# Later norm transposes, a later load of two x tiles and sixteen buffers for the last unit in a two-layer PEER decoder

**Profile.** How to read it: one execution, slowest core, us unless ns; L and a number is a source line. 1 busy time by engine, 2 the same in 40 slices (tenths; PEclk the granted TensorE clock), 3 DMA queues, 4 the chain that set the end, 5 groups by cost and what they waited for, 6 DMA issues and landing times.

```text
span 3072.0 us, 30851 instructions
## 1 busy us (share of the span) xinstructions
PE 2209.2 (72%) x9168; PEld 1015.1 (33%) x9168; DVE 2331.2 (76%) x5659; ACT 632.3 (21%) x2156; POOL 1970.0 (64%) x2114
## 2 busy tenths in 40 slices
PE   8949888987777666656644664676577777777777
PEld 6635343553222243323321332343222222222211
DVE  2377877788777789778977888789877767777774
ACT  2322231322011122212310322132211101110111
POOL 1036666667776676576667766666677666767675
PEclk9979999999999977678776887777899999999999
DMA  8879999999999999999999999999999999999998
GB/s 278 266 273 399 408 390 408 383 386 397 406 409 406 392 403 387 385 400 377 392 399 410 409 383 394 390 385 394 368 409 410 409 411 410 410 410 409 407 406 340
DMA packets 373268, 1191.01 MB, mean 388 GB/s; under 512 B 36720, under 2 KB 94576, under 8 KB 370544
## 3 DMA queue, kind: packets, MB, share of 16 engines
q0 software_dynamic: 294912, 1073.87, 89.0%
q1 hardware_dynamic: 78192, 115.17, 11.0%
HBM read 1173.69 MB, written 27.00 MB: 391 GB/s over the span
## 4 chain that ended last, share of the span: by engine, by line
DMA 29%; DVE 27%; PE 19%; POOL 13%; issue 11%; ACT 1%; SPq 0%; DVEq 0%; POOLq 0%; ACTq 0%
DMA u_ring<-in_peer_u,expert 16%; DMA v_ring<-in_peer_v,row_expert 12%; DVE u_ring L1512 10%; POOL u_ring L565 6%; POOL v_ring L565 6%; PE qk_bank L901 4%; PE acc L1112 4%; PE acc L1129 3%; PE vo_bank L908 2%; DVE h L1520 1%; DVE h L1365 1%; DVE x_cur L1508 1%; PE vo_bank L1043 1%; DVE rest L1446 1%; DVE half_idx L1448 1%
## 5 line engine op out<-in xcount | busy, mean ns | idle before, releaser
L1512 DVE CUSTOM_DVE_ANT_0 u_ring<-u_ring,x_cur 128x1024 f32<-128x1024 f32 x1024 | 1226.2, 1218 | 430.9 <-DMA u_ring<-in_peer_u,expert 416.2
L565 POOL DMA_INDIRECT v_ring<-in_peer_v,row_expert x1024 | 977.3, 954 | 600.3 <-issue 261.9
L565 POOL DMA_INDIRECT u_ring<-in_peer_u,expert x1024 | 975.1, 952 | 347.2 <-issue 290.3
L1112 PE MATMUL acc<-v_ring,weight 128*32 128x512 f32 x2496 | 951.8, 638 | 275.1 <-DMA v_ring<-in_peer_v,row_expert 240.6
L1112 PEld LDWEIGHTS acc<-v_ring,weight 128*32 128x32 f32 x2496 | 208.1, 113 | 930.9 <-DMA v_ring<-in_peer_v,row_expert 548.2
L1129 PE MATMUL acc<-v_ring,weight 128*32 128x512 f32 x1600 | 288.0, 856 | 276.3 <-DMA v_ring<-in_peer_v,row_expert 267.7
L901 PE MATMUL qk_bank<-xT,peer_w 128*128 128x256 f32 x992 | 228.4, 386 | 0.0
L758 ACT ACTIVATE weight<-row_mask,row_coef 128x32 f32<-128x32 f32 x1024 | 224.0, 307 | 2.2
L741 ACT ACTIVATE gelu_exp<-g 128x16 f32<-128x16 f32 x64 | 13.8, 216 | 986.6 <-DVE g L1529 986.6
L901 PEld LDWEIGHTS qk_bank<-xT,peer_w 128*128 128x128 f32 x992 | 187.5, 193 | 44.7 <-issue 20.6
L1129 PEld LDWEIGHTS acc<-v_ring,weight 128*32 128x32 f32 x1600 | 58.4, 139 | 430.0 <-issue 423.7
(11 more groups left out here) (212 smaller groups left out, 2579.7 us busy)
## 6 DMA issues: line engine op xcount, KB each, us to landing
peer_w<-peer_laid SPq DMA_DIRECT2D x20, 1152.0 KB, 8.3
u_ring<-in_peer_u,expert POOLq DMA_INDIRECT x1024, 12.0
v_ring<-in_peer_v,row_expert POOLq DMA_INDIRECT x1024, 12.0
peer_laid<-in_peer_w_query SPq DMA_DIRECT2D x10, 1024.0 KB, 7.4
peer_w<-in_peer_w_query SPq DMA_DIRECT2D x8, 1024.0 KB, 16.8
wo<-in_sb_w_o SPq DMA_DIRECT2D x15, 512.0 KB
wo<-in_sw_w_o SPq DMA_DIRECT2D x30, 256.0 KB, 8.1
w_queries<-in_sw_w_qkv SPq DMA_DIRECT2D x3, 2048.0 KB, 38.8
```

The lines of the kernel that those rows point to most:

```text
L565: pool.indirect_dma_start(ring[:, slot, :], None, table.rearrange("l e d -> (l e) d"), bass.IndirectOffsetOnAxis(ap=rows, axis=0), element ...
L1112: ins = pe.matmul(acc[c][g * GROUP_ROWS:(g + 1) * GROUP_ROWS, :], weight[:, octet_of(k), :], v_ring[:, k % SLOTS, c * BANK:(c + 1) * BANK] ...
L1512: dve.tensor_tensor_reduce(row, row, x_cur[:], 1.0, 0.0, ALU.mult, ALU.add, hid[:, n % 2, k:k + 1]).then_inc(u_slots_free, 1)
```

**Starting point.**

- median of 3 runs: 3070.13 us (3065.82 to 3076.53)
- profiled execution, its own time: 3073.89 us
- its span: 3072.0 us
- granted TensorE clock, mean: 0.879
- busy: PE, DVE, ACT, POOL: 72%, 76%, 21%, 64%
- DMA: 1191.01 MB, mean 388 GB/s
- queue of the gathers: 89.0% of 16 engines
- queue of all other transfers: 11.0%

**Computes.**

```python
def reference(x, ...):
    h = x
    for i in range(2):
        h = h + (stick_breaking_attention if i == 0 else sliding_window_attention)(rmsnorm(h, ...), ...)
        h = h + peer(rmsnorm(h, ffn_norm[i]), ...)
    return h

def peer(x, w_query, sub_keys, expert_u, expert_v):
    ...
    expert = i1 * PEER_KEYS + i2                      # (tokens, 8 heads, 16)
    gate = softmax(cand_s, axis=-1)
    h = einsum('cd,chkd->chk', xc, expert_u[ec])
    coef = gc * gelu(h)
    return einsum('chk,chkd->cd', coef, expert_v[ec])
```

**Change tried.** Three things. In a norm slot TensorE takes v sets up to the twelfth ahead of the transposes, where it took six before (four where sets are taken by fours). The load of x tiles 2 and 3 is issued in the third pass of the lead-in's loop over pairs, where it was issued ahead of that loop. The last unit's sixteen v sets go to eight buffers of `u_ring` and eight of `v_ring`, in the order `LAST_ORDER`, the first two being gathered ahead of the unit before's last two; its sum is added and its tile stored in two halves of 512 columns.

```diff
+LAST_ORDER = [0, 1, 2, 8, 3, 9, 4, 10, 5, 11, 6, 12, 7, 13, 14, 15]
...
             load_pair0(0)
-            for t in range(NT, TT):
-                sp.dma_start(h[:, t, :], x_tiles[t]).then_inc(x_landed[2], 16)
-
...
                 store_kv(i, i % 2)
+                if i == 2:
+                    for t in range(NT, TT):
+                        sp.dma_start(h[:, t, :], x_tiles[t]).then_inc(x_landed[2], 16)
...
-            for t in range(NT):
-
-                sp.wait_ge(acc_added, ALL_UNITS - NT + t + 1)
-                sp.dma_start(out_tiles[NT + t], h[:, NT + t, :]).then_inc(out_stored, 16)
-            sp.wait_ge(out_stored, 16 * TT)
+            sp.wait_ge(acc_added, ALL_UNITS - 1)
+            sp.dma_start(out_tiles[TT - 2], h[:, TT - 2, :]).then_inc(out_stored, 16)
+            sp.wait_ge(last_half_added, 1)
+            sp.dma_start(out_tiles[TT - 1][:, 0:BANK], h[:, TT - 1, 0:BANK]).then_inc(out_stored, 16)
+            sp.wait_ge(acc_added, ALL_UNITS)
+            sp.dma_start(out_tiles[TT - 1][:, BANK:D], h[:, TT - 1, BANK:D]).then_inc(out_stored, 16)
+            sp.wait_ge(out_stored, 16 * (TT + 1))
...
-            for n in range(ALL_UNITS + 1):
+            def last_gather(k):
+
+                o, m = octet_of(k), ALL_UNITS - 1
+                if k == 0:
+                    pool.wait_ge(row_expert_ready, ALL_UNITS)
+                if k < SLOTS:
+                    pool.wait_ge(u_slots_free, TOPK * ALL_UNITS + k + 1)
+                    gather(peer_v, u_ring, k, row_expert[:, m % 2, o:o + 1], m, u_landed)
+                else:
+                    pool.wait_ge(v_slots_free, TOPK * m + k - SLOTS + 1)
+                    gather(peer_v, v_ring, k - SLOTS, row_expert[:, m % 2, o:o + 1], m, v_landed)
+
+            for n in range(ALL_UNITS):
                 m = n - 1
                 for k in range(TOPK):
...
                     if m >= 0:
+                        if n == ALL_UNITS - 1 and k == TOPK - 2:
+                            last_gather(0)
+                        if n == ALL_UNITS - 1 and k == TOPK - 1:
+                            last_gather(1)
                         o = octet_of(k)
...
+            for k in LAST_ORDER[2:]:
+                last_gather(k)
...
+            def last_unit_rows():
+
+                n = ALL_UNITS - 1
+                pe.wait_ge(acc_added, n)
+                for k in LAST_ORDER:
+                    if k < SLOTS:
+                        pe.wait_ge(u_landed[k], 16 * (2 * ALL_UNITS + 1))
+                    else:
+                        pe.wait_ge(v_landed[k - SLOTS], 16 * (2 * n + 1))
+                    ring = u_ring if k < SLOTS else v_ring
+                    pe.wait_ge(weight_ready, n * TOPK + k + 1)
+                    g = k % GROUPS
+                    for c in range(HALVES):
+                        ins = pe.matmul(acc[c][g * GROUP_ROWS:(g + 1) * GROUP_ROWS, :], weight[:, octet_of(k), :],
+                                        ring[:, k % SLOTS, c * BANK:(c + 1) * BANK], start=(k < GROUPS),
+                                        stop=(k >= TOPK - GROUPS), skip_group_check=True)
+                        if k == TOPK - 1 and c == 0:
+                            ins.then_inc(last_half_done, 1)
+                    ins.then_inc(v_slots_free, 1)
...
                     if normed is not None or turned is not None:
+                        v_rows(6, 12)
                         pe.wait_ge(row_expert_ready, n + 1)
                         pe.wait_ge(row_coef_ready, n)
                         if normed is not None:
                             norm(2 * normed, normed)
                         else:
                             norm(2 * turned + 1, turned)
-                    v_rows(6, TOPK)
+                        v_rows(12, TOPK)
+                    else:
+                        v_rows(6, TOPK)
...
-            unit(ALL_UNITS - 1, 0, TOPK)
+            last_unit_rows()
...
-            add_unit(ALL_UNITS - 1)
+            part = h[:, TT - 1, 0:BANK]
+            dve.wait_ge(last_half_done, 1)
+            dve.tensor_tensor(part, acc[0][:], part, ALU.add).then_inc(last_half_added, 1)
+            part = h[:, TT - 1, BANK:D]
+            dve.wait_ge(v_slots_free, ALL_UNITS * TOPK + SLOTS)
+            dve.tensor_tensor(part, acc[1][:], part, ALU.add).then_inc(acc_added, 1)
```

More of the change, by code:

```diff
@@ L367, in build @@
         acc_added = sem("acc_added")
+        last_half_done = sem("last_half_done")
+        last_half_added = sem("last_half_added")
         dve_step = sem("dve_step")
@@ L571, in _ @@
             pool.wait_ge(kv_stored, 32 * PAIRS + CREDIT)
-            for n in range(ALL_UNITS + 1):
+            def last_gather(k):
[9 more added lines that the diff above has]
+            for n in range(ALL_UNITS):
                 m = n - 1
                 for k in range(TOPK):
[L575 to L579, removed]
+                    if k == 0:
+                        pool.wait_ge(expert_ready, n + 1)
+                    pool.wait_ge(u_slots_free, TOPK * n + k + 1)
+                    gather(peer_u, u_ring, k % SLOTS, expert[:, n % 2, k:k + 1], n, u_landed)
                     if m >= 0:
+                        if n == ALL_UNITS - 1 and k == TOPK - 2:
+                            last_gather(0)
+                        if n == ALL_UNITS - 1 and k == TOPK - 1:
+                            last_gather(1)
                         o = octet_of(k)
```

**Estimate beforehand.** The prediction took the kernel to be bound by its DMA queue where the change acts, so only gaps in the gathers can be won back. It summed 5 + 0.8 + 5.5 - 0.5 = 10.8 us to 3059.5 us, range 3053 to 3067.

**Effect.** Run time stayed within half a per cent, down by 0.2%.

| | before | after |
|---|---|---|
| median, 11 runs each | 3072.11 us (3064.59 to 3076.79) | 3065.80 us (3063.68 to 3068.96) |
| profiled execution, its own time | 3073.89 us | 3068.64 us |
| its span | 3072.0 us | 3066.7 us |

The ratio is 0.998, with a 95% interval of 0.9972 to 0.9988. The kernel is about 6 us faster; 10.6 us were forecast, counted from 3070.13 us, the median of the first three runs.

What follows compares the result with a forecast made beforehand.

Steps and rivals of the forecast that it cites:

- The tail: Last unit: sixteen buffers instead of eight close gaps in the stream of gathers; 5 us comes back.
- The sum and store by halves: End of the kernel: half of the 1.29 us final sum and part of the store now overlap; 0.8 us.
- The norm slots: Taking twelve rows before the transposes frees buffers and closes gaps in the gathers; together 5.5 us, 2.7 us in the last.
- the later transposes do no harm: Norm slots: transposes come some us later, but the next slot needs them only after the last v rows.
- Slot 19: Norm slot near 1065 us, share 0.83: taking twelve rows first frees the buffers; 1 us.
- the two slots put at 1 us each by estimate: Two norm slots whose rows the forecast had not read: 1 us gained in each.
- The x load: Lead-in: moving x of tiles 2 and 3 shifts 1 MB behind the third pair; 0.5 us lost.
- The way to a smaller gain: Norm-slot gaps refill later, x load stalls the fourth pair's weights by 3 us, half the tail remains: 3068 us.

**Why the forecast of 10.6 us came out as 6 us.**

A slot is one pass of the kernel's loop over 64 units; in each, GpSimd gathers 16 u sets and 16 v sets of 128 rows, 512 KB a set. A gather's semaphore is raised sixteen times, and the kernel waits for the 16th increment.

**The main cause.** The kernel gains about 6 us because TensorE takes twelve v sets ahead of the norm transposes; that part alone made it 4.9 us faster (ratio 0.9984, 0.9975 to 0.9993). The shown part is slot 43, one of the five norm slots: there GpSimd had waited 5.22 us for TensorE to free a buffer and all 16 DMA engines ran dry (0.6 us without a packet in flight). From the start of slot 43 to that of slot 48 it takes 209.2 and 209.5 us with the change against 211.6 to 212.5 us in six kernels without it. The tail's part alone gave 1 us (ratio 0.9997, 0.9988 to 1.0007), seen in the traces as 1.2 us behind the last landing. Moving the x load gave nothing (ratio 0.9999, 0.999 to 1.0008).

**The tail, forecast 5.8 us, measured 1 us: the step that failed.** The forecast took 5 us of it from the DMA share, which falls from 1.03 to 0.84, 0.68 and 0.70 in windows of the tail, and priced each dip as lost time that sixteen buffers give back. The share is a mean over 16 engines, and a gather is done when the last of them is. One engine was 6 to 7 us behind the other fifteen at the tail's start, with work queued all the time. Sixteen buffers closed the dips and brought the last 15th increment forward by 5 to 6 us; from the start of slot 63 to the last landing it took 61.57 us before and 61.65 us after. The late engine's work says it in advance: at slot 63's start 48 gathers are still to land (16 u sets of this unit, 16 v sets of the unit before and 16 of this one), at 1.28 us each 61.4 us. That such dips cost nothing was shown by a run of its own: with GpSimd held back once for about 7 us in slot 58, the mean share lacked 5.2 us of full rate, slots 55 to 62 took 296.50 us against 296.58, and the kernel's ratio was 1.0001 (0.9991 to 1.001); the lag of the 16th increment behind the 15th fell from 5.5 to 0.4 us instead.

**The sum and store by halves, forecast 0.8 us.** Right in kind, a little small: from the last landing to the end it took 6.34 us before and 5.12 us after.

**The norm slots, forecast 5.5 us, measured 4.9 us (2.2 to 7.7).** The mechanism was right for slot 43: TensorE stood before the transposes while landed v sets kept their buffers, GpSimd waited, and the gathers stopped. The size there, 2.7 us forecast and 2.7 us measured, is luck. The forecast priced one window, with a share of 0.47; with its neighbours, down to 0.90, the dip lacks 5.1 us. Measured are 4.3 us gained in slots 43 and 44 and 1.6 us lost again in slots 45 and 46 (83.8 us for the two, against 81.9 to 82.5 in six kernels without the change). So the forecast that the later transposes do no harm isn't borne out: they now begin 33.6 us after slot 43's start, before it was 23.1 us, and the two slots from 45 on are longer. Whether the one causes the other isn't shown.

The split over the other slots was wrong. Slot 19 was given 1 us because its share falls to 0.83; its engines were 5.3 us apart, the late one never ran dry, and it gained nothing (85.30 and 85.44 us for slots 19 to 21, against 85.22 to 85.44). The change didn't free its buffers sooner either: GpSimd waits 8.69 us for TensorE there with it and 8.72 us without, since the first four v sets that TensorE takes there wait for their landings. Of the two slots put at 1 us each by estimate, slot 33 gained nothing and slot 29 perhaps 1 us. Where the remaining 1 to 2 us of the total lie stays open; the interval of the timed runs alone is wide enough to hold them.

**The x load, forecast +0.5 us.** Neither a loss nor a gain was measured. The two first traces seemed to show a gain of 1.8 us at slot 0's start, but with the old lead-in that start lies anywhere from 181.9 to 186.3 us.

**The forecast's sum.** Its four norm slots are 2.7, 1, 1 and 1 us, which is 5.7 and not 5.5. Its terms then make 10.8 us, and the time given, 3059.5 us, is 10.6 us below the 3070.13 us that it set out from. Neither slip matters beside the 5 us of the tail. Against the 3072.11 us that eleven runs of the kernel before give, the same time would be 12.6 us less.

**The way to a smaller gain that the forecast named** was that gaps of the norm slots refill later because the following slots wait for other things. It was the right direction: 1.6 of 4.3 us went again in slots 45 and 46, where the traces show two landings about 0.95 us late each. Of the tail it expected half to remain, and nothing of its 5 us did: those gaps were empty from the start, since the engine that counts had none.

**What experiments left open.** A pause that levelled all engines ahead of slot 63 was to bring out a difference of 4 to 6 us between eight and sixteen buffers. It brought 1.5 us. With level engines eight buffers leave no gap either (share 1.02 to 1.03 up to 3070 us), since a gather then lands 6.5 to 9 us after its issue and not 13 to 15. The dips of the tail were thus an effect of the late engine, and not of eight buffers alone. No kernel without a late engine was made, so what the tail would take with level engines and no pause isn't known.

**What to carry to other kernels.**

A DMA share is a mean over engines, and a transfer lands with its slowest engine: before pricing a dip as lost time, look at how long gathers take from issue to landing on both sides of it, or at the 15th and 16th increments of their semaphore. If landings keep their even spacing through the dip, nothing is lost. More buffers only help where that spacing breaks. And a difference of 2 us between two single traces at the end of a lead-in is no finding until a second trace of the same lead-in has been read. A gain in one place is read together with what follows it: here 4.3 us in two slots were 2.7 us after two more.

**What the runs showed of the hardware that was not expected.**

One DMA engine falls behind the others in long saturated stretches, and a gap in the issue levels them again (5.5 to 0.4 us with the one hold in slot 58). The median lag of the 16th increment behind the 15th, for the gathers issued in 100 us from the given time, in the kernel before (us):

```
2180   0.39      2580   4.21
2280   0.23      2680   4.96
2380   1.62      2780   5.97
2480   3.27      2880   7.83
```

It grows in steps, most of them of 0.95 us. From 2300 to 3000 us two 16th increments in a row stood 0.5 to 1.0 us further apart than 1.28 us thirteen times; ten of these came within 2.6 us after an 8 KB packet of queue q14, the smaller of the two queues that the page of the profile calls "instruction", and the traces of two other kernels show the same ten. Not each of the 18 such packets is followed by one. The Trainium skill, page "Runtime: NRT & Kernel Launch", section "Instruction fetch mechanics", says that the sequencer of each engine fetches its next instructions by a DMA queue of its own while it executes; that these fetches are what delays the one engine is read from this coincidence and wasn't tested by a run. The same skill, page "DMA: Bandwidth & Descriptors", section "Latency and other measured facts", says that two of the 16 engines are usually slower than the rest in traces; the trace here doesn't name the engine.
